# Separate decay inputs for the two tiles of a pass, the second tile's made inside the first tile's steps

## The edit

The second tile gets tiles of its own for everything that part 1 of `dtc` makes (LL, RR, DTW, EX, DECSEL), placed in free space of WDA and in new buffers; RR is kept as two halves. The waits for the earlier user of these buffers are now on the same tile index of the pass before (`slot_before`). In `walk` the two calls of `dtc` for the second tile leave the place between the two runs of steps and go into `second_inputs`: part 0 after the norm of query chunk 1, part 1 after that of chunk 3. The write of BM, which shares its place in WDA with half of RR, waits for the second tile's last decay matmul.

```diff
@@ -132,8 +132,10 @@
         WU = [WUA[:, i * 2048:(i + 1) * 2048].rearrange("p (k n) -> p k n", k=8) for i in range(3)]
         PT = [WUA[:, i * 2048:(i + 1) * 2048].rearrange("p (g a q) -> p g a q", g=2, a=2) for i in range(2)]
         LT = WUA[:, 4096:5120].rearrange("p (h t) -> p h t", h=8)
-        RR = [WUA[:, 5120:6144].rearrange("p (h t) -> p h t", h=8), sb("RRJ", [32, 8, 64], BF16)]
         WDA = sb("WDA", [128, 4224], BF16)
+        RR = [[WUA[:, 5120 + g * 512:5632 + g * 512].rearrange("p (h t) -> p h t", h=4) for g in range(2)],
+              [r.rearrange("p (h t) -> p h t", h=4) for r in (WDA[:, 2048:2560], sb("RR1", [128, 512], BF16)[:])]]
+        RRJ = sb("RRJ", [32, 8, 64], BF16)
         WD = [WDA[:, i * 1408:(i + 1) * 1408].rearrange("p (f n) -> p f n", f=11) for i in range(3)]
         MT = [WDA[:, i * 1024:(i + 1) * 1024].rearrange("p (h t) -> p h t", h=8) for i in range(2)]
         UNI = sb("UNI", [128, 11 * NP], BF16)
@@ -145,7 +147,7 @@
         XBCh = UNI[:, 5120:8210].rearrange("p (c t) -> p c t", c=6)
         SQ2 = [UNI[:, 10260:10772], UNI[:, 10772:11284]]
         GM = [UNI[:, 11284 + 256 * i:11540 + 256 * i].rearrange("p (g t) -> p g t", g=2) for i in range(2)]
-        LL = [UNI[:, 11796:11924], sb("LLJ", [32, 64], BF16)]
+        LL = [UNI[:, 11796:11924], WDA[:, 4096:4224], sb("LLJ", [32, 64], BF16)]
         UN2 = sb("UN2", [128, 4096])
         ACC = [[UN2[:, (2 * i + u) * 1024:(2 * i + u + 1) * 1024] for u in range(2)] for i in range(2)]
         SZ = [UN2[:, 0:2048].rearrange("p (b n) -> p b n", b=4), UNI[:, 7168:8192].bitcast(F32).rearrange("p (b n) -> p b n", b=1)]
@@ -176,13 +178,13 @@
         DGX = sb("DGX", [128, 24, 128], BF16)
         FEN = sb("FEN", [128, 2])
         DTR, DTA, DT, DTG = [sb(n, [128, 32]) for n in ("DTR", "DTA", "DT", "DTG")]
-        DTW = [sb("DTW", [128, 32]), sb("DTWJ", [64, 8])]
+        DTW = [sb("DTW0", [128, 32]), sb("DTW1", [128, 32]), sb("DTWJ", [64, 8])]
         ADT4 = sb("ADT4", [128, 4, 4, 8])
         LND4 = sb("LND4", [128, 4, 4, 8])
         ADM = sb("ADM", [64, 4, 8])
         AH, AW, WR = [sb(n, [128, 128], BF16) for n in ("AH", "AW", "WR")]
-        EX = [sb("EX%d" % i, [128, 96]) for i in range(2)]
-        DECSEL = [sb("DECSEL%d" % i, [128, 4, 4]) for i in range(2)]
+        EX = [sb("EX%d" % i, [128, 96]) for i in range(3)]
+        DECSEL = [sb("DECSEL%d" % i, [128, 4, 4]) for i in range(3)]
         SSQ = sb("SSQ", [128, 2, 2])
         IDF = sb("IDF", [128, 128])
         IDB = sb("IDB", [128, 128], BF16)
@@ -307,6 +309,12 @@
             for a, b in zip(own, own[1:]):
                 kin_before[b[0]] = a
+        slot_before = {}
+        for i in range(3):
+            own = [(j, t) for j, t in jobs if t.idx == i]
+            for a, b in zip(own, own[1:]):
+                slot_before[b[0]] = a
+
         def back(j, b, k):
             n = turn[j, b] - k
@@ -435,12 +443,16 @@
                 u.qk(e, pi, l, t1, q)
                 yield
                 u.stat(e, pi, l, t1, q)
+                if q == 3:
+                    u.dtc(e, pi, l, t1, 1)
                 yield
                 if q == 0:
                     u.raw(e, pi, l, t1, 5)
                     yield
                     u.vdt(e, pi, l, t1)
                     yield
+                if q == 1:
+                    u.dtc(e, pi, l, t1, 0)
         def first_output(u, e, pi, l, t0):
             for d in range(7):
@@ -480,15 +492,12 @@
                 u.conv(e, pi, l, t1, 0)
                 u.conv(e, pi, l, t1, 1)
                 u.ssl(e, pi, l, t0, 3)
-                u.dtc(e, pi, l, t1, 0)
                 for c in range(2, 6):
                     u.conv(e, pi, l, t1, c)
                 for b in range(t1.nb):
                     u.zed(e, pi, l, t1, b)
                     if b % 2:
                         next(md, None)
-                    if b == 1:
-                        u.dtc(e, pi, l, t1, 1)
                 if smp:
                     sample_inputs(u, e, pi, l)
                 seq = [(t1, b) for b in range(4)] + ([(JT, 0)] if smp else [])
@@ -688,13 +697,13 @@
                 for r_ in room(bank):
                     e.wait_ge(*r_)
             if t.sample:
-                e.matmul(PP[two][0:64, 0:512], lhsT=LL[1][:, :], rhs=RR[1][:, :, :], start=True, stop=False)
+                e.matmul(PP[two][0:64, 0:512], lhsT=LL[2][:, :], rhs=RRJ[:, :, :], start=True, stop=False)
                 mm = e.matmul(PP[two][0:64, 0:512], lhsT=IDB[0:64, 0:64], rhs=MASKS[:].unsqueeze(1).to_broadcast([64, 8, 64]),
                               start=False, stop=True)
             else:
                 for g in range(2):
-                    e.matmul(PP[two][:, g * 512:(g + 1) * 512], lhsT=LL[0][32 * b:32 * b + 32, :],
-                             rhs=RR[0][32 * b:32 * b + 32, 4 * g:4 * g + 4, :], start=True, stop=False)
+                    e.matmul(PP[two][:, g * 512:(g + 1) * 512], lhsT=LL[t.idx][32 * b:32 * b + 32, :],
+                             rhs=RR[t.idx][g][32 * b:32 * b + 32, :, :], start=True, stop=False)
                 for g in range(2):
                     mm = e.matmul(PP[two][:, g * 512:(g + 1) * 512], lhsT=IDB[:],
                                   rhs=MASKN[:].unsqueeze(1).to_broadcast([128, 4, 128]), start=False, stop=True)
@@ -1106,16 +1115,16 @@
                              func=AF.Ln).then_inc(*act("lnd", j))
             else:
                 e.wait_ge(*on("dtm", j))
-                if j in kin_before:
-                    jb, tb_ = kin_before[j]
+                if j in slot_before:
+                    jb, tb_ = slot_before[j]
                     e.wait_ge(*on("t1", (jb, tb_.nb - 1)))
                     e.wait_ge(*on("dtw", jb))
                 o = bk("dtm", j)
                 if t.sample:
-                    e.activation(out=EX[t.sample][0:64, 0:64], in_=o[0:64, 128:192], func=AF.Exp)
-                    e.activation(out=EX[t.sample][:, 64:96], in_=o[:, 192:224], func=AF.Exp).then_inc(*act("ex", j, fr("dtm", j)))
+                    e.activation(out=EX[t.idx][0:64, 0:64], in_=o[0:64, 128:192], func=AF.Exp)
+                    e.activation(out=EX[t.idx][:, 64:96], in_=o[:, 192:224], func=AF.Exp).then_inc(*act("ex", j, fr("dtm", j)))
                 else:
-                    e.activation(out=EX[t.sample][:], in_=o[:, 128:224], func=AF.Exp).then_inc(*act("ex", j, fr("dtm", j)))
+                    e.activation(out=EX[t.idx][:], in_=o[:, 128:224], func=AF.Exp).then_inc(*act("ex", j, fr("dtm", j)))
         def act_qk(e, pi, l, t, q):
             j = (pi, l, t.idx)
@@ -1394,20 +1403,23 @@
             e.wait_ge(*on("aw", j))
             e.tensor_scalar(out=WR[:P, :W], in0=AW[:P, :W], scalar1=MSK[:P, 2:3], scalar2=MSK[:P, 1:2], op0=ALU.mult,
                             op1=ALU.add).then_inc(*dve("wr", j))
-            if j in kin_before:
-                jb, tb_ = kin_before[j]
+            if j in slot_before:
+                jb, tb_ = slot_before[j]
                 e.wait_ge(*on("dec", (jb, tb_.nb - 1)))
                 e.wait_ge(*on("xw", (jb, tb_.nb - 1)))
                 e.wait_ge(*on("hd", (jb, tb_.nb - 1)))
-            e.tensor_scalar(out=LL[t.sample][:P, :W], in0=AW[:P, :W], scalar1=MSK[:P, 1:2], scalar2=MSK[:P, 2:3], op0=ALU.mult, op1=ALU.add)
+            e.tensor_scalar(out=LL[t.idx][:P, :W], in0=AW[:P, :W], scalar1=MSK[:P, 1:2], scalar2=MSK[:P, 2:3], op0=ALU.mult, op1=ALU.add)
             e.wait_ge(*on("wr", j))
-            e.tensor_tensor(out=RR[t.sample][:P, :, :W], in0=WR[:P, :W].unsqueeze(1).to_broadcast([P, 8, W]),
-                            in1=SELB[:P, :].unsqueeze(2).to_broadcast([P, 8, W]), op=ALU.mult).then_inc(*dve("lr", j))
+            for g in range(1 if t.sample else 2):
+                lo, n = 4 * g, 8 if t.sample else 4
+                r_ = e.tensor_tensor(out=RRJ[:] if t.sample else RR[t.idx][g], in0=WR[:P, :W].unsqueeze(1).to_broadcast([P, n, W]),
+                                     in1=SELB[:P, lo:lo + n].unsqueeze(2).to_broadcast([P, n, W]), op=ALU.mult)
+            r_.then_inc(*dve("lr", j))
             e.wait_ge(*on("ex", j))
-            e.tensor_tensor(out=DTW[t.sample][:QB, :nb8], in0=DT[:QB, :nb8], in1=EX[t.sample][:QB, 32:32 + nb8], op=ALU.mult).then_inc(*dve("dtw", j))
-            dv = EX[t.sample][:, 64:96].rearrange("p (b h) -> p b h", h=8)
-            e.tensor_copy(out=DECSEL[t.sample][0:64, :, :], in_=dv[0:64, :, 0:4])
-            e.tensor_copy(out=DECSEL[t.sample][64:128, :, :], in_=dv[64:128, :, 4:8]).then_inc(*dve("dsel", j))
+            e.tensor_tensor(out=DTW[t.idx][:QB, :nb8], in0=DT[:QB, :nb8], in1=EX[t.idx][:QB, 32:32 + nb8], op=ALU.mult).then_inc(*dve("dtw", j))
+            dv = EX[t.idx][:, 64:96].rearrange("p (b h) -> p b h", h=8)
+            e.tensor_copy(out=DECSEL[t.idx][0:64, :, :], in_=dv[0:64, :, 0:4])
+            e.tensor_copy(out=DECSEL[t.idx][64:128, :, :], in_=dv[64:128, :, 4:8]).then_inc(*dve("dsel", j))
```

(9 more changed lines are left out.)

## What the kernel has to compute

```python
dt = jax.nn.softplus(dt_raw + dt_bias)
a = -jnp.exp(a_log)
acs = jnp.cumsum(dtc * a, axis=2)                          # along a chunk
decay = exp(acs_t - acs_s) for s <= t, else 0              # per head
y_diag = einsum(scores * decay, dtc, xc)
decay_end = jnp.exp(acs[:, :, -1:, :] - acs)
chunk_states = einsum(decay_end * dtc, bc, xc)
chunk_decay = jnp.exp(acs[:, :, -1, :])
h = chunk_decay * h + chunk_states                         # from chunk to chunk
y = y_diag + einsum(cc, h_prev) * exp(acs) + d_skip * x
...
o = banded_sink_attention(q, k, v)                         # q, k normalised, window 128
x = x + g1 * (concat(y, o) @ w_out)
x = x + g2 * mlp(x)
```

## Where the time went without the edit

| what | value |
|---|---|
| median of 3 runs | 3566.48 us (3563.73 to 3873.64) |
| the profiled execution, own time | 3568.95 us |
| its span on the slowest core | 3567.4 us |
| spans of the 8 cores | 3549.6 to 3567.4 us |
| granted TensorE clock, mean of each core | 0.965 to 0.968 |
| PE busy | 3236.9 us (91%) |
| DVE busy | 2066.8 us (58%) |
| ACT busy | 1670.8 us (47%) |
| POOL busy | 1090.3 us (31%) |
| chain that ended last, by engine | PE 76%, ACT 6%, issue 5%, DMA 5%, DVE 5% |
| ACT table loads from 1457 to 1475 us | 6 of 1.28 us |

### One profiled run, no edit

The page is one execution under the profiler, slowest core; times in us unless marked ns, Lnnn a source line. Parts: engine busy times, 40 slices in busy tenths (PEclk is TensorE's granted clock), DMA queues, the critical chain, the costliest instruction groups (busy, mean ns, idle before and its releaser), DMA issues.

```text
span 3567.4 us, 57421 instructions; the slowest of 8 cores (3549.6 to 3567.4 us)
## 1 busy us (share of the span) xinstructions
PE 3236.9 (91%) x17964; PEld 1475.8 (41%) x17964; DVE 2066.8 (58%) x3627; ACT 1670.8 (47%) x2458; POOL 1090.3 (31%) x1107
## 2 busy tenths in 40 slices
PE   3888998899989999899989998899997899888999
PEld 1333443344444444344443443344443344433444
DVE  3446454576447674585545663475544768446856
ACT  2454235643465245752466344652356434364522
POOL 2333231333123340433123430433313334124322
PEclk9889999999999999999999999999998999998999
DMA  9458540374405630184504731165521453203343
GB/s 167 80 94 139 99 80 1 54 118 80 135 3 98 113 54 6 29 139 75 135 13 76 115 60 17 25 103 93 104 79 27 81 92 63 34 3 67 60 69 88
DMA packets 115328, 264.58 MB, mean 74 GB/s; under 512 B 28256, under 2 KB 35296, under 8 KB 114528
## 3 DMA queue, kind: packets, MB, share of 16 engines
q0 software_dynamic: 80048, 214.81, 37.1%
q1 hardware_dynamic: 34992, 46.09, 4.2%
HBM read 455.72 MB, written 20.84 MB: 134 GB/s over the span
## 4 chain that ended last, share of the span: by engine, by line
PE 76%; ACT 6%; issue 5%; DMA 5%; DVE 5%; POOL 1%; ACTq 0%; DVEq 0%; SPq 0%; another core or an unknown queue 0%; POOLq 0%
PE pp L919 32%; PE pp L886 16%; PE pp L873 5%; PE pp L580 5%; PE pp L606 3%; PE pp L595 2%; PE pp L632 2%; PE pp L567 2%; PE pp L811 1%; DMA WDA<-wdn 1%; DMA XT<-xT 1%; DMA WUA<-wup 1%; DVE HTB L1316 1%; PE pp L619 1%; ACT TMPN L1139 1%
## 5 line engine op out<-in xcount | busy, mean ns | idle before, releaser
L919 PE MATMUL pp<-HTB,WUA 128*128 128x512 bf16 x4832 | 1068.4, 381 | 15.3 <-DMA WUA<-wup 7.8
L1225 ACT ACTIVATE UN<-pp,VEC 128x1024 f32<-128x1024 f32 x352 | 424.0, 1205 | 905.4 <-PE pp L919 890.6
L919 PEld LDWEIGHTS pp<-HTB,WUA 128*128 128x128 bf16 x4832 | 470.5, 98 | 580.7 <-issue 33.5
L1937 POOL TENSOR_TENSOR UNI<-UN 128x1024 bf16<-128x1024 f32 x176 | 415.1, 2358 | 645.7 <-ACT UN L1241 431.1
L886 PE MATMUL pp<-UNI,WDA 128*128 128x512 bf16 (+1 forms) x2464 | 500.1, 364 | 35.6 <-DVE ACS L1618 18.0
L1591 DVE SCALAR_TENSOR_TENSOR UN<-pp,VEC,UN 128x1022 f32<-128x1022 f32 x352 | 451.1, 1282 | 26.5 <-DVE UN L1588 0.9
L1649 DVE SCALAR_TENSOR_TENSOR XT<-pp,MOD,XT 128x512 f32<-128x512 f32 x256 | 186.3, 749 | 407.3 <-PE pp L886 407.0
L886 PEld LDWEIGHTS pp<-UNI,WDA 128*128 128x128 bf16 x2464 | 225.2, 99 | 304.9 <-issue 53.7
L1579 DVE SCALAR_TENSOR_TENSOR UN<-pp,VEC,UN 128x1023 f32<-128x1023 f32 x176 | 225.6, 1282 | 155.2 <-ACT UN L1225 155.1
L580 PE MATMUL pp<-HTB,WINA 128*128 128x512 bf16 (+1 forms) x864 | 212.6, 396 | 43.1 <-DVE HTB L1316 30.4
L873 PE MATMUL pp<-HTB,WINA 128*128 128x512 bf16 (+1 forms) x1152 | 236.0, 360 | 11.7 <-DVE XT L1546 6.0
(11 more groups left out here) (321 smaller groups left out, 4105.5 us busy)
## 6 DMA issues: line engine op xcount, KB each, us to landing
WUA<-wup POOLq DMA_DIRECT2D x151, 512.0 KB, 6.5
WDA<-wdn POOLq DMA_DIRECT2D x100, 352.0 KB, 6.1
WINA<-win POOLq DMA_DIRECT2D x56, 514.0 KB, 9.2
XT<-xT SPq DMA_DIRECT2D x65, 256.0 KB, 5.9
WINA<-wout POOLq DMA_DIRECT2D x64, 256.0 KB, 9.8
yT<-XT SPq DMA_DIRECT2D x64, 256.0 KB, 4.4
SMP<-wup POOLq DMA_DIRECT2D x25, 512.0 KB, 9.6
HS<-wada POOLq DMA_DIRECT2D x20, 512.0 KB, 6.5
```

Of the source, the lines that this page charges most:

```text
L919: mm = e.matmul(BK[two[ti]][:, :], lhsT=WU[f % wn(g)][:, k, u * 128:(u + 1) * 128], rhs=HTB[:, k, ti * 512:(ti + 1) * 512], start=k == 0, ...
L1225: e.activation(out=ACC[f % 2][u], in_=PP[two][:], func=AF.Identity, scale=VEC[:, l, col:col + 1], bias=VEC[:, l, 226 + u * 22 + f:227 + u ...
L1937: e.tensor_tensor(out=ACTT[:, f % 11, 0:1024], in0=ACC[f % 2][0], in1=ACC[f % 2][1], op=ALU.mult).then_inc(*pool("act", (g, f)))
```

## A guess before measuring

TensorE, busy 91% of the span, was taken to bound the kernel. Gross gain 21 us less 11 us for moved work gives 10 us: 3566.5 to 3556 us, range 3544 to 3571 us.

## On the chip

Change in run time: -0.35%.

The change takes 0.9965 of the time before (95% interval 0.9952 to 0.9977, 20 runs of each), about 12.5 us less of 3566; measured a second time, on another occasion, it takes 0.9981 (0.9969 to 0.9993), about 7 us less. The forecast of 3556 us, 10 us less, lies between the two. Medians over all runs are 3559.34 us after and 3579.26 us before; they hold runs in which one die was slowed, which the ratios leave out. The profiled execution took 3559.47 us (3568.95 before), with a span of 3557.9 us on its slowest core.

The account below looks back on a forecast made before the run.

Parts of the forecast that it names:

- TensorE waits for the second tile's decay inputs between the two runs of steps, and this goes.: Mixer, six of eight stages: 13.2 us of waits and 1.0 us of matmuls each go, 19 us; gross gain 21 us.
- The other two stages save only their matmuls, 2 us.: Two stages with the sample tile's work in between: no such wait, only 1.0 us of decay matmuls leaves each, 2 us.
- Why the chain was late.: Between the runs of steps: TensorE waits for the last small VectorE operations of the decay inputs, 2.2 us each, six times.
- Of the moved work's "5 us or so" 1.4 us per stage comes through, 11 us in all.: First tile's steps: of about 5 us of moved work, 1.4 us lengthens each of eight stages, 11 us lost.
- a round trip of 3.68 us less a table load of 1.28: Moved into the first tile's steps: VectorE idles 3.68 us for ScalarE, shorter without its table load of 1.28 us.
- TensorE's share of busy time, 56.75 of 65 us: First tile's steps: TensorE busy 56.75 of 65 us, so there is room for moved work, though the steps are chained.
- The strongest way to be slower: First tile's steps: round-trip stall holds later in-order work; 3.5 us comes through eight times, 28 against 21, about 3574 us.
- The sum.: Whole kernel: 21 us gross gain less 11 us from moved work, 10 us faster, 3556 us.

## Looking back

### Why the prediction held, and which of its steps did not

The measured outcome is 0.9965 of the time, and 0.9981 the second time. Its cause has two parts, and the forecast had one of them. The larger part came unasked (on the chip where all three kernels ran, the mean span of the eight cores was 3555.5 us before, 3551.0 with the new buffers and the old order, 3547.3 with the whole change): the change makes RR by two VectorE instructions instead of one, which puts 16 more instructions into VectorE's program. With one useless VectorE instruction added to each of the 16 chains that make RR, and nothing else changed, the kernel took 0.9983 of the time (0.9971 to 0.9995); with RR in two halves alone 0.9977; with all the new buffers but the old order 0.9979 and 0.9978. At one place the traces show how. VectorE has a stall of 0.35 us at a fixed place of its program; before, that place was the query norm for which TensorE waits at the start of the last stage's first block, and with the added instructions it is another, where VectorE has time, and the block is 2.2 to 2.8 us shorter. How the rest of this part's 6 to 8 us comes about is not shown.

The other part is the new order of the work. Between profiles with the same new buffers it took 25.4 us out of the stretch from the second tile's first convolution gate to its first decay Exp, and put 19.5 us into the last block of the first tile's steps: 6 us net by these two sections. The mean span of the eight cores gives 3.7 us for it (0.9 to 6.5).

- *TensorE waits for the second tile's decay inputs between the two runs of steps, and this goes.* Right. The wait of 13.2 us in six times has gone (five of 2.5 to 2.6 us and one of 0.5 on the slowest core, not 2.2 us each), and the stretch has lost 25.4 us against a forecast of 21. With the second tile's decay inputs left out wholly, the stretch is 149.8 us, against 151.0 with the change, so little more was to be had there.
- *The other two stages save only their matmuls, 2 us.* Mis-sized, low: they gave 3.2 and 2.4 us between the first two profiles. The step left out that TensorE waits there for ScalarE, for the Square of the sample tile's own norm; this wait fell from 6.0 to 2.7 us in these two stages, already with part 0 alone moved (2.8 us). Over all eight stages TensorE's idle time in the stretch fell by 17.3 us, and its busy time by 7.9 us, which is the five matmuls.
- *Why the chain was late.* The forecast laid the wait at the VectorE chain's end. With part 0 alone moved the wait fell from 14.0 to 5.0 us although that chain of 2.9 us stayed: what made it late was first of all ScalarE, which loaded a table for part 0 and another behind it, so that in the fourth stage the Exp began 3.2 us after its matmuls had ended. With part 0 gone ScalarE waited there for the matmuls, and the Exp began 1.5 us after them. The Trainium skill, page "ScalarE: Activation LUTs", section "What ACT_TABLE_LOAD costs", gives about 1283 ns for the load; the trace agrees with 1.28 us in every row.
- *Of the moved work's "5 us or so" 1.4 us per stage comes through, 11 us in all.* This is the step that missed: 19.5 us came through, 2.4 us a stage. (Its terms, 1.0 us of matmuls, a round trip of 3.68 us less a table load of 1.28, and a chain of 2.9 us, add up to 6.3 us and not 5; without its table load the round trip left VectorE idle for only 0.80 us.) Part 0 alone cost 13.7 us, and it moves no matmul at all. ScalarE takes its Exp and Ln, with a stop for VectorE of 0.68 us in between, ahead of the Square that TensorE needs next; in the fourth stage TensorE's wait there went from 0.86 to 2.23 us. In the last block of all eight stages, mean of the cores, the wait for the Square went from 7.8 to 19.1 us with part 0 alone moved, and 3.3 us of that came back in shorter waits for the query norms. In all TensorE was idle 7.3 us longer and busy 6.5 us longer. It had no more matmuls to do, but the clock was lower: the time by which the granted clock fell short of full speed (the length times one minus the clock) went from 5.4 to 13.6 us in this block. Part 1, with its matmuls of 1.0 us a stage and a VectorE chain of 2.9 us, added only 5.8 us. The forecast took TensorE's share of busy time, 56.75 of 65 us, for room; that idle time is waits in a chain, and a round trip put in a chain lengthens it.
- *The strongest way to be slower*, 3.5 us coming through in each stage, did not come; 2.4 us lies halfway between it and the 1.4 us of the forecast.
- *The sum.* 21 - 11 = 10 us was forecast; 25.4 - 19.5 = 6 us is what the order gave by the sections, and about 3 us more came, with the added instructions, in the first blocks of the first tile's steps (83.6 us before, 80.5 us in the change's two profiles, 79.3 us in the four with one more instruction and the old order). That the total came out near the forecast is luck: the moved work cost 8 us more than forecast, the stretch gave 4 us more, and the rest came from instructions that the forecast did not count.

What stays open: the first block of the last stage accounts for 2.2 to 2.8 us of the 6 to 8 us that the added instructions bring in the timed runs, and the first blocks of all eight stages for 4.3 us. No other single place stands out of the scatter between cores (2 to 3 us in a section). The new order also changes which VectorE instructions stand at the fixed stalls, and no run separates this from the 3.7 us of the order.

### What to carry to other kernels

Before a gain under half a per cent is put down to an idea, run the kernel with the idea's side effects alone, and once with a harmless instruction added where the idea adds one: here that by itself gave 0.9983. Work moved off the critical stretch is not priced by the idle share of the place it goes to, but by whose next result stands behind it in the same engine's order; a round trip between two engines cost 1.7 us a stage there without a single matmul, the five matmuls and VectorE's chain behind them 0.7 us. And where TensorE waits a little more, look at the granted clock behind the wait too: of the 13.7 us that the round trip cost, 6.5 were the same matmuls taking longer.

### What the runs showed of the hardware

VectorE stalls at fixed places of its program. In the trace's list of VectorE's records (its waits for semaphores are records too), counted from the program's start in order of time, an idle time of 0.38 to 0.43 us right ahead of a record, on at least six of eight cores, stands at 23 of the 58 records whose number leaves 59 when divided by 128; no other remainder has more than four such. The idle time is 0.396 to 0.400 us at most of them, 0.42 at the longest, where 0.045 us is usual, so each costs about 0.35 us. Record 6203 is one of them in both kernels: before the change it is the last query norm of the last stage, for which TensorE waits; with one more instruction in each chain it falls among the small steps of the decay chain, and the norm is record 6218.

The trace ties these places to the loading of the program. On the slowest core of the kernel before, a DMA packet of 8192 bytes of the kind "instruction" (queue q14 of the profile's page) starts within 1 us behind 25 of these 58 records, and 0.67 us behind record 6203; behind records with remainder 20 or 100 none does. The Trainium skill, page "Runtime: NRT & Kernel Launch", section "Instruction fetch mechanics", tells of an engine's instructions being fetched in blocks of 256, at a cost that is mostly hidden. Here the distance is 128 records, and the 0.35 us are not hidden where TensorE waits for that instruction; the measurement decides. No run changed how the program is loaded, so that the fetch causes the stall is likely, but not shown.

The slip of 0.35 us went with a longer time at the lower clock. At the start of the last stage's first block TensorE had waited 1.23 us with the slip and 0.88 us without it. With it the granted clock was at the lower level, 1.2 GHz, for 6.8 us on all 16 cores of the two profiles of the kernel before; without it for 3.4 us or not at all on all 56 cores of the seven profiles with added instructions and all decay inputs made. The wait alone does not settle it: with the second tile's decay inputs left out, one of eight cores had 6.8 us behind a wait of 0.91 us.
